# Gate and up projection of the first feed-forward layer as seven quarter products per tile pair, with the activated tiles passed through HBM

## The edit

- The gate and the up tile of a pair, and the two halves of the contraction (512 channels each), form a 2 x 2 block matrix; the two contraction halves and the two halves of the positions form the other. The product of the two is made of seven products of 128 x 512 by 512 x 512 (Strassen in Winograd's form) in place of eight, each still in three passes. Products accumulate onto one another in PSUM where the form allows it.
- The seven operand sets of the activations are made once, split into high and low, and fill SBUF from 88 KB up; `xT` is not kept there and is loaded again from the input before the down projection.
- GpSimd makes four sums of weight quarters per pair (512 elements a partition each), then the low parts; ScalarE makes the high parts and copies three partial results out of PSUM; VectorE adds the rest and multiplies.
- The activated tiles (float32) are stored to HBM (11.5 MB) and loaded again for the down projection, which now runs after all 22 pairs, in parts of 8, 8 and 6 tiles; there they are split.
- The modulation matrix is loaded in half tiles and reduced by a chain of eight VectorE multiply-adds of 256 elements into PSUM, beside pairs 2 to 15.
- The rotary angles are computed in halves of 512 positions, beside the down projection.

```diff
+DOWN = ((0, 8), (8, 8), (16, 6))
+STEPS_A, STEP_B, STEP_C = (0, 2, 4, 6), (3, 5), 1
+GROUP = (0, 0, 1, 1, 2, 2, 3)
+GROUP_END = (1, 3, 5, 6)
+SEQ = [(0, 0), (0, 1), (1, 0), (1, 1)] + [(r, j) for r in (0, 1) for j in range(2, 7)]
+SEQ += [(r, j) for r in range(2, FT) for j in range(7)]
+AT = {s: i + 1 for i, s in enumerate(SEQ)}
+GROUPS_FIRST = [(0, 0), (1, 0), (0, 1), (0, 2), (0, 3)]
+GROUPS = GROUPS_FIRST + [(r + 1, GROUP[j]) for r, j in SEQ if j in GROUP_END and r + 1 < FT and (r, j) != (0, 1)]
...
+        hid_keep = nc.dram_tensor("hid_keep", (P, FT, T), F32, kind="Internal").ap()
...
+        w_x = [sb(f"w_x{j}", 24 * j, [7, 4, P]) for j in range(2)]
+        w_h, w_l = sb("w_h", 38, [7, 4, P], F32R), sb("w_l", 52, [7, 4, P], F32R)
+        w_h1, w_l1 = sb("w_h1", 14, [2, 4, P], F32R), sb("w_l1", 18, [2, 4, P], F32R)
+        s_hi = [sb(f"set_hi{j}", 88 + 16 * j, [4, 512], F32R) for j in range(7)]
+        s_lo = [sb(f"set_lo{j}", 96 + 16 * j, [4, 512], F32R) for j in range(7)]
+        x_b11, x_b12 = sb("x_b11", 152, [4, 512]), sb("x_b12", 144, [4, 512])
+        x_b21, x_b22 = sb("x_b21", 176, [4, 512]), sb("x_b22", 192, [4, 512])
+        t1, t2, t3, t4 = sb("t1", 160, [4, 512]), sb("t2", 184, [4, 512]), x_b12, x_b21
+        acc0, sq0 = sb("acc0", 168, [T]), sb("sq0", 184, [4, 512])
...
     # SyncE
+            def load_pair(r):
+                if r >= 2:
+                    sp.wait_ge(s_glo, SPLIT[(r - 2, 3)])
+                for i, at in enumerate((0, 4)):
+                    sp.dma_start(w_x[r % 2][:, at:at + 2], a["w_gu1"][r][:, 2 * i:2 * i + 2]).then_inc(x_loaded[r % 2], 16)
+            def load_ada(c):
+                if not 0 <= c < 2 * (ADA_ALL - ADA_FIRST):
+                    return
+                if c < 2:
+                    sp.wait_ge(s_prod, AT[(1, 1)])
+                elif c >= ADA_RING:
+                    sp.wait_ge(s_ada_c, c - ADA_RING + 1)
+                sp.dma_start(ada[c % ADA_RING][:], a["w_ada"][ADA_FIRST + c // 2][:, 4 * (c % 2):4 * (c % 2) + 4]).then_inc(
+                    s_ada[ADA_FIRST + c % ADA_RING], 16)
+            def store_hid(r, t):
+                sp.wait_ge((s_h0, s_h1)[t], r + 1)
+                sp.dma_start(hid_keep[:, r, half(t)], (g0[r % 2], g1)[t][:]).then_inc(s_h1st if t else s_h0st[r % 2], 16)
+            def load_hid(f):
+                if f >= 4:
+                    sp.wait_ge(s_hid_hi, f - 3)
+                sp.dma_start(hid_raw[f][:], hid_keep[:, f]).then_inc(s_hraw[f % 4], 16)
...
     # TensorE
+            def pair_step(r, j):
+                pe.wait_ge(s_glo, SPLIT[(r, GROUP[j])])
+                if j == 0 and r >= 2:
+                    pe.wait_ge(s_g1act, r - 1)
+                elif j == 1 and r:
+                    pe.wait_ge(s_add, ADDED[(r - 1, 1)])
+                elif j == 2:
+                    pe.wait_ge(s_snap, SNAP[(r, 0)])
+                elif j == 3 and r:
+                    pe.wait_ge(s_add, ADDED[(r - 1, 5)])
+                elif j == 4:
+                    pe.wait_ge(s_snap, SNAP[(r, 2)])
+                elif j == 5:
+                    pe.wait_ge(s_snap, SNAP[(r, 3)])
+                elif j == 6:
+                    pe.wait_ge(s_add, ADDED[(r, 4)])
+                wh, wl = w_ops(r, j)
+                out_, opens = pair_bank(r, j), j in (0, 1, 3)
+                for k in range(4):
+                    if r == 0:
+                        if j < 4:
+                            pe.wait_ge(s_set_pool, 4 * j + k + 1 if j < 2 else 2 * j + 5 + k // 2)
+                        else:
+                            pe.wait_ge(s_set_dve, 2 * j - 7 + k // 2)
+                    first = opens and k == 0
+                    mm(out_, wl[:, k], s_hi[j][:, k], start=first, stop=False, skip_group_check=not opens)
+                    mm(out_, wh[:, k], s_lo[j][:, k], start=False, stop=False, skip_group_check=not opens)
+                    ins = mm(out_, wh[:, k], s_hi[j][:, k], start=False, stop=(k == 3), skip_group_check=not opens)
+                ins.then_inc(s_prod, 1)
...
+            for r, j in SEQ:
+                pair_step(r, j)
+                f = r - ADA_AT
+                if j == 2 and 0 < f <= ADA_TILES:
+                    ada_sum(ADA_FIRST + ADA_PER * f - 1)
+                if j == 4 and 0 <= f < ADA_TILES:
+                    ada_sum(ADA_FIRST + ADA_PER * f)
+            for p, (f0, cnt) in enumerate(DOWN):
+                n1 = DT_ * p
+                ops = hid_hi[f0:f0 + cnt], hid_lo[f0:f0 + cnt], cnt
...
     # ScalarE
+            def group_hi(r, g):
+                if (r, g) not in GROUPS_FIRST:
+                    act.wait_ge(s_prod, AT[(r - 1, GROUP_END[g])])
+                act.wait_ge(*loaded(r))
+                if g:
+                    act.wait_ge(s_sums, r + 1)
+                src, hi, _ = group_ops(r, g)
+                fn(hi, src, ACT.Copy).then_inc(s_ghi, 1)
+            def snapshot(r, j):
+                if r:
+                    act.wait_ge(s_add, ADDED[(r - 1, {0: 1, 2: 5, 3: 4}[j])])
+                act.wait_ge(s_prod, AT[(r, j)])
+                fn({0: p1, 2: u_, 3: p7}[j][:], pair_bank(r, j), ACT.Copy).then_inc(s_snap, 1)
+            def hid_split(f):
+                act.wait_ge(s_hraw[f % 4], 16 * (f // 4 + 1))
+                fn(hid_hi[f][:], hid_raw[f][:], ACT.Copy).then_inc(s_hid_hi, 1)
...
+            for r, j in SEQ:
+                if j in (0, 2, 3):
+                    snapshot(r, j)
+                elif j == 1:
+                    act.wait_ge(s_add, ADDED[(r, 1)])
+                    fn(g0[r % 2][:], g0[r % 2][:], ACT.Silu).then_inc(s_g0, 1)
+                elif j == 6:
+                    act.wait_ge(s_prod, AT[(r, 6)])
+                    if r:
+                        act.wait_ge(s_h1st, 16 * r)
+                    fn(g1[:], pair_bank(r, j), ACT.Silu).then_inc(s_g1act, 1)
+                if (r + 1, GROUP[j]) in SPLIT and j in GROUP_END and (r, j) != (0, 1):
+                    group_hi(r + 1, GROUP[j])
+                if (r, j) == (FT - 1, 1):
+                    split(0)
+                    split(1)
...
     # VectorE
+            def ada_chain(e):
+                total = psS[:, ADA_W * (e % 2):ADA_W * (e % 2) + ADA_W]
+                for k in range(8):
+                    c = 2 * (e - ADA_FIRST) + k // 4
+                    if k % 4 == 0:
+                        dve.wait_ge(s_ada[ADA_FIRST + c % ADA_RING], 16 * (c // ADA_RING + 1))
+                    w, ck = ada[c % ADA_RING][:, k % 4], c_act[:, k:k + 1]
+                    if k == 0:
+                        ch.link(v.tensor_scalar(total, w, ck, None, ALU.mult))
+                    elif k < 7:
+                        ins = v.scalar_tensor_tensor(total, w, ck, total, ALU.mult, ALU.add)
+                        if k == 3:
+                            ins.then_inc(s_ada_c, 1)
+                            dve.wait_ge(s_ada_c, c + 1)
+                        else:
+                            ch.link(ins)
+                    else:
+                        dve.wait_ge(s_ada_mm, e - 1)
+                        v.scalar_tensor_tensor(ada_red[:, ada_place(e)], w, ck, total, ALU.mult, ALU.add).then_inc(s_ada_red, 1)
+                        dve.wait_ge(s_ada_red, reduced(e))
+                        dve.sem_inc(s_ada_c, 1)
...
+            dve.wait_ge(s_x0, 16)
+            for d in range(4):
+                dve.wait_ge(s_hi0, d + 1)
+                v.scalar_tensor_tensor(t1[:, d], x_b12[:, d], shift1(d), x_b11[:, d], ALU.add, ALU.subtract).then_inc(s_t, 1)
+            for d in range(4):
+                dve.wait_ge(s_t, d + 1)
+                v.scalar_tensor_tensor(t2[:, d], x_b22[:, d], shift1(4 + d), t1[:, d], ALU.add, ALU.subtract).then_inc(s_t, 1)
+            for d in range(4):
+                v.scalar_tensor_tensor(t3[:, d], x_b22[:, d], dshift[:, d:d + 1], x_b12[:, d], ALU.add, ALU.subtract).then_inc(s_t, 1)
+            dve.wait_ge(s_t, T2_DONE)
+            dve.wait_ge(s_set_pool, 8)
+            for q in range(2):
+                both = slice(2 * q, 2 * q + 2)
+                v.tensor_tensor(t4[:, both], x_b21[:, both], t2[:, both], ALU.subtract).then_inc(s_t, 2)
+            def lo_in_place(j, src, q, hi_count):
+                dve.wait_ge(s_thi, hi_count)
+                both = slice(2 * q, 2 * q + 2)
+                v.tensor_tensor(s_lo[j][:, both], src[:, both], s_hi[j][:, both].bitcast(F32), ALU.subtract).then_inc(s_set_dve, 1)
+            for q in range(2):
+                lo_in_place(4, t1, q, 5 + q)
+            for q in range(2):
+                lo_in_place(5, t4, q, 7 + q)
+            for q in range(2):
+                for d in (2 * q, 2 * q + 1):
+                    dve.wait_ge(s_thi, 9 + d)
+                    ins = v.scalar_tensor_tensor(s_lo[6][:, d], x_b22[:, d], shift1(4 + d), s_hi[6][:, d].bitcast(F32),
+                                                 ALU.add, ALU.subtract)
+                ins.then_inc(s_set_dve, 1)
```

(159 more changed lines are left out.)

388 lines of the change are left out of this document (180 added, 208 removed).

## The computation

```python
mod = (silu(c) @ w_ada + b_ada).reshape(b, 9, D)
h = rmsnorm(x, norm1_w) * (1 + sc1) + sh1
g, u = split(h @ ffn1_w_gu, 2, axis=-1)          # 1024 -> 2 x 2816
x = x + 0.5 * g1 * ((silu(g) * u) @ ffn1_w_down) # 2816 -> 1024
h = rmsnorm(x, norm2_w) * (1 + sc2) + sh2        # then the mixer: attention and SSD branches
...
x = x + 0.5 * g3 * swiglu_2(...)                 # own 128 positions only
return rmsnorm(x, final_norm_w)
```

## Where the time went without the edit

| what | value |
|---|---|
| three runs | 1665.04, 1683.44, 1754.68 us |
| span of the profiled execution (slowest core) | 1665.2 us; cores 1655.6 to 1665.2 us |
| mean granted TensorE clock, both dies | 0.978 |
| TensorE (PE) busy | 1545.7 us, 93%, 7044 matmuls |
| weight load (PEld) | 1251.0 us, 75% |
| VectorE (DVE) / ScalarE (ACT) / GpSimd (POOL) busy | 851.8 / 538.7 / 622.6 us |
| HBM read / written | 176.08 MB / 1.05 MB |

### One profiled run, no edit

One profiled execution on the slowest core, in us unless ns is written; L12 is line 12 of the kernel. 1 busy time (PEld: TensorE's weight loads), 2 busy tenths in 40 slices (PEclk: granted clock), 3 DMA queues, 4 the chain that ended last, 5 costly groups with the idle time before them and its releaser, 6 DMA issues.

```text
span 1665.2 us, 16999 instructions; the slowest of 8 cores (1655.6 to 1665.2 us)
## 1 busy us (share of the span) xinstructions
PE 1545.7 (93%) x7044; PEld 1251.0 (75%) x7044; DVE 851.8 (51%) x709; ACT 538.7 (32%) x632; POOL 622.6 (37%) x255
## 2 busy tenths in 40 slices
PE   2899999999999999999899999989898989988797
PEld 0578888888888888888678888778777877766675
DVE  4856751266327420016953433555555565667775
ACT  3521110111111211113443222333433433465664
POOL 0434442243324323324533332232322232156696
PEclk9899999999999999999999999999999999989899
DMA  9244422333132121113231110322222221267693
GB/s 266 98 152 152 146 76 57 114 144 125 48 140 76 32 70 51 51 39 95 70 102 39 51 64 26 106 84 64 81 84 77 64 77 63 73 248 275 230 340 135
DMA packets 40395, 178.22 MB, mean 107 GB/s; under 512 B 4480, under 2 KB 5632, under 8 KB 29184
## 3 DMA queue, kind: packets, MB, share of 16 engines
q1 hardware_dynamic: 40320, 177.15, 32.4%
HBM read 176.08 MB, written 1.05 MB: 106 GB/s over the span
## 4 chain that ended last, share of the span: by engine, by line
PE 78%; DVE 11%; ACT 4%; issue 3%; DMA 2%; POOL 1%; SPq 0%; DVEq 0%; ACTq 0%
PE psG L643 20%; PE psG L645 20%; PE psG L644 20%; PE psS L630 3%; DVE act_t L1650 2%; PE psG L992 2%; PE psU L815 2%; DMA xT<-in_x 1%; PE psU L887 1%; PE psG L994 1%; PE psG L993 1%; DVE xs L1445 1%; PE psU L853 1%; PE psU L835 1%; DVE piece_lo L1741 1%
## 5 line engine op out<-in xcount | busy, mean ns | idle before, releaser
L1901 POOL TENSOR_TENSOR w_lo<-w_raw,w_hi 128x1024 fp32r<-128x1024 f32 (+4 forms) x120 | 290.8, 2424 | 775.0 <-ACT w_hi L1029 775.0
L643 PE MATMUL psG<-h_hi,w_lo 128*128 128x512 f32 x1296 | 530.5, 409 | 9.6 <-DVE h_lo L1450 3.6
L645 PE MATMUL psG<-h_hi,w_hi 128*128 128x512 f32 x1296 | 511.9, 395 | 0.0
L644 PE MATMUL psG<-h_lo,w_hi 128*128 128x512 f32 x1296 | 511.7, 395 | 0.0
L1029 ACT ACTIVATE w_hi<-w_raw 128x1024 fp32r<-128x1024 f32 (+4 forms) x121 | 118.0, 975 | 645.9 <-PE psG L645 514.8
L643 PEld LDWEIGHTS psG<-h_hi,w_lo 128*128 128x128 f32 x1296 | 247.7, 191 | 66.8 <-issue 8.3
L644 PEld LDWEIGHTS psG<-h_lo,w_hi 128*128 128x128 f32 x1296 | 247.6, 191 | 53.8 <-issue 5.3
L645 PEld LDWEIGHTS psG<-h_hi,w_hi 128*128 128x128 f32 x1296 | 247.1, 191 | 53.3
L1946 POOL TENSOR_TENSOR piece_lo<-piece_raw,piece_hi 128x768 fp32r<-128x768 f32 (+1 forms) x53 | 151.4, 2879 | 81.9 <-ACT piece_hi L1258 81.7
L1514 DVE TENSOR_TENSOR tmp<-tmp,psG 128x1024 f32<-128x1024 f32 x22 | 26.9, 1221 | 254.1 <-PE psG L645 254.1
L643 PE MATMUL psG<-hid_hi,w_lo 128*128 128x512 f32 x352 | 138.0, 392 | 2.0 <-POOL w_lo L1901 2.0
(11 more groups left out here) (258 smaller groups left out, 1850.0 us busy)
## 6 DMA issues: line engine op xcount, KB each, us to landing
piece_raw<-in_w_pieces SPq DMA_DIRECT2D x51, 1024.0 KB, 7.3
ada<-in_w_ada SPq DMA_DIRECT2D x28, 1024.0 KB, 5.0
w_raw<-in_w_gu SPq DMA_DIRECT2D x44, 512.0 KB, 4.4
w_raw<-in_w_win SPq DMA_DIRECT2D x37, 512.0 KB, 3.6
side_raw<-in_w_side SPq DMA_DIRECT2D x24, 512.0 KB, 4.1
ada_start<-in_w_ada SPq DMA_DIRECT2D x8, 1024.0 KB, 27.8
own_w<-in_w_own SPq DMA_DIRECT2D x14, 512.0 KB, 4.5
w_raw<-in_w_dn SPq DMA_DIRECT2D x16, 384.0 KB, 3.2
```

The lines of the kernel that those rows point to most:

```text
L643: mm(out_, w_lo[:, j, k, :], hi[:, k, half(t)], start=(k == 0), stop=False)
L644: mm(out_, w_hi[:, j, k, :], lo[:, k, half(t)], start=False, stop=False)
L645: return mm(out_, w_hi[:, j, k, :], hi[:, k, half(t)], start=False, stop=(k == kt - 1))
L1901: g.tensor_tensor(w_lo[:, n % 2, 0:kt], w_raw[:, n % 2, 0:kt], w_hi[:, n % 2, 0:kt].bitcast(F32), ALU.subtract).then_inc(w_lo_done, 1)
```

## Measured

Change in run time: -0.97%.

The kernel after takes 0.9903 of the time before, 95% interval [0.9879, 0.9926]: 1648.21 us against 1665.03 us by the medians of 20 runs each, 16.8 us less. A gain of 37 us was forecast. The profiled execution has a span of 1647.0 us (cores 1637.2 to 1647.0). At times some cores or a whole die are granted a lower clock, on the chip of the first four experiments often, so ratios leave the slowed runs out and those four experiments are read by instants inside their traces.

The account below looks back on a forecast made before the run. TensorE was taken to bound the first feed-forward stage; 60 us saved less 10, 6 and 3 us gave 41 us. From about 1,665 us before, 1,628 us was expected, range 1,604 to 1,665.

Parts of the forecast that it names:

- The saving: Gate and up projection: 2,112 matmuls become 1,848, 264 fewer on busy TensorE at 0.226 us each, 60 us.
- The loss at the start: First pair: TensorE has 24 us of products during some 40 us of set-making; 16 us idle against 6.0, so 10 us.
- The length of the sets: Start: VectorE's 32 scalar_tensor_tensor at about 1.0 us and six two-block subtractions at about 1.2 us, some 40 us.
- The loss at the change to the down projection: After the last Silu: returned tiles are split by ScalarE copy and GpSimd subtraction, 1.0 + 2.4 us plus hand-offs, 6 us.
- The small waits: Between the seven steps: small waits, 3 us lost.
- the named risk: GpSimd's weight sums and low parts per pair: 13.8 us, taken as some 15 us, hidden within TensorE's 19.0 us.
- The way in which GpSimd would have bound the stage: GpSimd needs some 21.5 us per pair, 2.5 us over, 55 us for 22 pairs; 19 us at ends; about 1,690 us.
- The sum: Whole kernel: saving less losses at start, end and small waits, 60 - 10 - 6 - 3 = 41 us.

Follow-up runs that it names:

- the first four experiments: Kernel after with pair 0's first addition earlier (1685.6 us); x behind hidden tiles (1.0035); GpSimd's low parts after t4 (0.9867); eighth product per pair (lowest 1701.7 us).

## Review

### Why the prediction was wrong

**The main cause.** The change removes 264 matmuls from a stage that TensorE bounds, worth 60 us, and nearly two thirds of that is lost at the two ends of the stage. The largest loss is a single wait of 29.4 us at the start, from 80.4 to 109.8 us: in this kernel TensorE may not write a PSUM bank again until VectorE has added its content, and that addition of 0.7 us stands, in VectorE's program, behind some 50 us of operand sets that TensorE's next products don't need yet. With VectorE's first two additions and ScalarE's first four copies moved ahead of that work, and nothing else changed, the projection ended 10.6 us earlier. That is about half of what the forecast missed; the rest lies in waits for the sets themselves and in the change to the down projection, below. The whole kernel then took 0.985 of the time before instead of 0.990, with intervals that overlap.

**The saving, right.** Forecast: 264 matmuls at 0.226 us, 60 us. Measured, by adding a product of 12 matmuls to each of 20 pairs: every such pair was 2.72 us longer, so 0.2267 us each and 59.8 us for 264.

**The loss at the start, the step that failed.** The prediction gave TensorE nine products to do while VectorE made the sets, charged 16 us of idleness against 6.0 us before, and so 10 us. It took for granted that each product could start once its own set was there. (Only eight products stand ahead of the last one of pair 0, which is 2.7 us less work to hide behind.) At 109.8 us TensorE had done 36 matmuls of the stage, three products; the kernel before had done 145 by then and two sums of modulation tiles, of 0.45 us each, which the change moves to later pairs. 109 x 0.2267 + 0.9 = 25.6 us, and at 150 us the lag is the same (103 matmuls and five sums): some 26 us, 16 us more than charged. After the idle wait TensorE went on at the lower of the two clock levels (1.2 GHz; the granted clock is 0.54 over 80 to 110 us): nine matmuls took 3.7 us in place of 2.0 us. That is not added to the 26 us, as the kernel before has a wait of 2.8 us there too, up to 109.1 us, and the same mean granted clock, 0.96, from 109.8 to 150 us. By the Trainium skill, "TensorE: Matmul & The Clock Gate", "What's actually happening", matmuls on a cold array run at half rate; the trace agrees, with starts 0.43 us apart after the wait and 0.23 us later on. With the order mended TensorE had done 96 matmuls at 109.8 us, and its lag at 150 us was some 16 us: of the 16 us above the charge the order is 10 us. The other 6 us are waits for the sets and for one more addition that still stood behind them (4.9 us).

**The length of the sets, missed but not what decided.** Forecast about 40 us of VectorE, from 1.0 us for each operation; measured 51 us. It began some 5 us earlier than in the kernel before (57.8 against 62.6 us), since x (landed at 21.3 against 26.7 us) and the last of the eight modulation tiles loaded ahead (46.7 against 51.0 us) came in sooner, so only about 6 us of this remained. The excess lies in operations that run beside GpSimd: the four that make the intermediate sum t3, with both inputs in SBUF, took 2835 ns each beside GpSimd's low parts and 743 ns with GpSimd held back, while the sixteen operations that take one input from PSUM ran at 745 ns beside GpSimd. The Trainium skill, "SBUF — State Buffer", "Who interferes with whom", states that the two engines share one pair of ports under an exclusive lock, that a VectorE instruction with two SBUF inputs contends for it with a GpSimd instruction that reads SBUF, and that one with at most one SBUF input does not; both numbers agree. Holding GpSimd back brought the end of the projection only 4.0 us forward, as later low parts on VectorE grew slower in exchange.

**The loss at the change to the down projection.** Forecast 6 us for a copy and a subtraction after the last Silu; measured a gap of 8.7 us (536.5 to 545.2 us) and 11 matmuls that took 4.8 us at clock 0.50, 2.3 us above their usual time, and 1.2 us in the last pair, for a PSUM copy that stands behind ScalarE's high parts of the first down weights: 12 us, 6 us more. The tiles were late because they queue behind 4 MB of x: the first was issued at 524.3 us and ready for ScalarE at 541.6 us. With x spread around the urgent loads the gap was 4.2 us and the stretch up to the end of the layer 5.3 us shorter. With x simply put last, the last store of an activated half tile queued behind it for 19.1 us, SyncE waited for that store, and TensorE then waited 6.7 us for a weight tile. The Trainium skill, "DMA: Bandwidth & Descriptors", "Queues, rings and completion order", has the descriptors of one issuing queue consumed in ring order on each engine; the trace agrees, as what is issued behind x lands behind it (x at 539.6 us, the first tile at 541.5 us).

**The small waits and GpSimd, right or better.** Charged 3 us for hand-offs between the seven steps; the extra product lengthened every pair by its full 2.72 us, so there are next to none. GpSimd was the named risk: it was busy 213 us of 300 in the steady part, 13.8 us of a pair's 19.4 us, the low end of the forecast. The way in which GpSimd would have bound the stage was priced at about 1,690 us, but its own terms give 1,665 - 60 + 55 + 19 = 1,679 us.

**The sum.** Forecast 60 - 10 - 6 - 3 = 41 us, which from 1,665 us gives 1,624 us; the forecast of 1,628 us, 37 us of gain, is 4 us above its own sum. Measured 60 - 26 - 12 = 22 us; the end of the first layer is 21.6 us earlier when the two slowest cores are compared (816.8 and 795.2 us) and 17.9 us by the medians of the eight. The 4 us between the two lie at the start: the slowest core of the kernel before was the furthest behind there, with 145 matmuls done at 109.8 us where its eight cores had 145 to 173, median 155, and the kernel after had 36 to 43, median 37. By the medians the lag at 150 us is 119 matmuls and the sums, some 29 us, and 60 - 29 - 12 = 19 us. Behind the first layer nothing changed (847.2 us before, 847.3 us after, by the medians), and the kernel gained 16.8 us.

### What to carry to other kernels

Before an operation is moved to an engine that has a long block of preparation, list every small operation of that engine which frees a bank or a buffer for another, and place each where its inputs are ready, not where its group of code stands; one of 0.7 us behind 50 us made a wait of 29 us here, and moving it and the next one gave 10.6 us. When one such link is mended, look for the next of the same form before judging the theory: here moving one of two gave half, and a third was left. And a large load that is not urgent, issued ahead of small urgent ones, or of a store that the issuing engine waits for, is paid as a wait by whoever comes behind it: split it and place it in the gaps.

### What the runs showed of the hardware

- VectorE's scalar_tensor_tensor of 512 float32 elements took 743 ns with both inputs in SBUF when GpSimd was idle, the same as 745 ns with one input in PSUM, and 2835 ns beside GpSimd subtractions of 1,024 elements, which took 2.6 us each there. In the kernel before, such operations took 1004 ns beside a GpSimd that was idle half the time, and a slowdown of 3.8 times was not expected from that.
- In steady state a float32r matmul of 512 columns with its weight load costs 0.2267 us when added to a busy TensorE (2.72 us for 12 in each pair, the same on all eight cores), although the rows give it a duration of about 390 ns.
- A load of 0.5 MB issued behind four loads of 1 MB was ready 17.3 us after its issue; the median of the 22 hidden tiles' loads is 7.0 us. A store of 0.25 MB issued right behind the same four loads took 19.1 us to land.
